# Mixture-of-experts stage: token rows placed and summed on TensorE, not through DRAM

## The chip, the cores and the metric

One core of a Trainium2 chip runs the whole program in one launch. The time is the device time of one execution in microseconds (us). TensorE (PE in the profile) multiplies, VectorE (DVE), ScalarE (ACT) and GpSimd (POOL) work elementwise, SyncE (SP) only issues DMAs; 16 DMA engines move data between DRAM and the on-chip memory (SBUF). TensorE writes its results to PSUM, from which the other engines read.

## The reference, cut to what matters

Two layers over 512 tokens of width 1024. Layer 0 mixes with an RWKV-7 and pooling mixer (mixer A), layer 1 with differential attention (mixer C), and each layer ends in a mixture of 32 SwiGLU experts of hidden width 512. Every token goes to two experts; its result is the weighted sum of both. All is float32.

```
for layer in range(2):
    x = x + mixer(rmsnorm(x, norm_mix[layer]))
    h = rmsnorm(x, norm_ffn[layer])                       # (512, 1024)
    group = argmax(softmax(h @ w_group + b_group))        # top 1 of 4 groups
    top2 of the 8 experts of the group; wts = softmax(top_v) * g_w
    xp = zeros((P, D)).at[dest].set(h[tok_s])             # rows sorted by expert
    yp = (silu(xb @ w_gate[e]) * (xb @ w_up[e])) @ w_down[e]   # block by block
    x = x + zeros((n_tok, D)).at[tok_s].add(yp[dest] * wt_s)
return rmsnorm(x, final_norm)
```

## The kernel before

Each of the five engines has a program of its own, written out by hand; semaphores join them. Tokens lie on partitions in four tiles of 128 (`x_sb[:, i, :]`, NT = 4), a row is 1024 wide (D). Each expert owns a block of 64 slots (TB); tokens that don't fit go to one of 15 extra blocks, run only if needed. In this input layer 1 needs one extra block and layer 0 none.

The stage of one layer, as `norm`, `router`, `experts` and `combine` of the engines write it:

- `norm` (VectorE and ScalarE) makes `hnT`, the normed tokens transposed, for the router's logits, and `rows_normed` (VectorE) makes `hn`, the normed tokens as rows.
- `router` (VectorE) picks two experts for each token and works out its slot for each choice, `sf` of 128x8, then writes it as an integer to `slot_ix` (the CAST at L1529).
- GpSimd scatters the rows of `hn` to the DRAM tensor `expert_rows` with eight indirect DMAs. ScalarE's queue brings back 64 rows of one expert at a time (`load_rows`). The DRAM rows must be zero where no token lands, so 16 MB of them are written with zeros during mixer A, from SyncE's queue.
- For each expert TensorE runs eight transposes of its 64 rows (L985, L987), then 16 pairs of passes for gate and up (`mm_in`, L994 on the lower 64 columns of the array's output and L995 on the upper 64; float32, eight chunks of the contraction, each in two passes), four transposes of the hidden values (L1000, L1002) and the down product (L1008). ScalarE makes the tanh (L1928) and the copies (L1934), VectorE the hidden values (L1549, L1552) and the output copy (L1555), and ScalarE's queue stores the 64 output rows to the DRAM tensor `expert_out`.
- At the end GpSimd gathers the two output rows of each token with eight indirect DMAs, and `combine` on VectorE (L1607) adds them to `x_sb` with their weights.

TensorE's order in one step is: hidden transposes of expert e-1, block transposes of e+1, gate/up of e, down of e-1. SyncE's queue loads the weights of the experts, 3 x 2.1 MB each, in order into six slots of SBUF, so up to two experts ahead; a slot's load starts when TensorE has finished with what was in it.

Two more places of the kernel serve as measures below: the products of mixer C in `fp32r`, a form of float32 that needs one pass (L731), and products of 64-row operands in mixer A (L759, L760) where one uses the lower half of the array's rows and the other the upper.

## Time and profile before

| what | value |
| --- | --- |
| time, median of 3 runs (least, most) | 1949.22 us (1936.96, 1956.58) |
| the profiled execution: time, span | 1943.18 us, 1941.6 us |
| busy: PE, DVE, ACT, POOL | 78%, 27%, 18%, 10% of the span |
| mean granted clock of TensorE | 0.882 of full speed |
| read from DRAM, written to it | 470.7 MB, 43.8 MB |
| first pass of gate/up, expert 0, layer 0 / layer 1 | 417.34 us / 1336.81 us |
| first pass of gate/up, expert 31, layer 0 / layer 1 | 937.48 us / 1857.02 us |

The 32 experts of a layer so take 520 us between the first and the last gate/up, twice; mixer A and the first router fill the 417 us before, mixer C and the second router the 399 us between the stages (from 937 to 1337, the end of layer 0's stage with them), and the end of the last stage and the final norm the last 85 us. The shares of busy time are averages over these parts; the stage itself has rows of its own below.

### The profile page before, as it was taken

The numbers are of one execution on the slowest core, as the hardware profiler recorded it, in microseconds if no ns is written. First come the engines' busy times: TensorE is split into PE (matmuls) and PEld (weight loads), VectorE is DVE, ScalarE is ACT, GpSimd is POOL, SyncE is SP. The second block draws the span as 40 slices with busy tenths as digits, with TensorE's granted clock in tenths as the row PEclk, the third lists the DMA queues.
The fourth block names the chain that finished last, engine by engine and source line by source line (L and its number), as shares of the span: only waits on it lengthen the run. The fifth ranks groups of instructions, "written<-read, shape, count | busy, mean of one in ns | idle before, by whom it ended". The sixth has DMA issues, their size and how long they took to land.

```text
span 1941.6 us, 24435 instructions
## 1 busy us (share of the span) xinstructions
PE 1510.6 (78%) x9856; PEld 841.4 (43%) x9856; DVE 516.4 (27%) x855; ACT 357.2 (18%) x770; POOL 189.2 (10%) x199
## 2 busy tenths in 40 slices
PE   6997789848777887878569987874788888777853
PEld 5675676513333333333257765652333333333321
DVE  3455535321111101111144456442011111011103
ACT  4632122200000000000032245420000000000001
POOL 3372131210000000000120001101000000000002
PEclk9998998968899888888889998896888988888986
DMA  8820001659999999999821230145999999999973
GB/s 277 311 66 23 4 3 32 265 185 365 398 397 395 398 402 396 406 402 396 330 97 59 71 130 1 44 173 200 374 403 398 400 401 397 394 402 398 399 293 136
DMA packets 80850, 515.53 MB, mean 266 GB/s; under 512 B 19594, under 2 KB 21130, under 8 KB 53835
## 3 DMA queue, kind: packets, MB, share of 16 engines
q1 hardware_dynamic: 55114, 455.97, 59.7%
q10 hardware_dynamic: 20624, 35.47, 5.5%
q0 software_dynamic: 5040, 23.07, 3.2%
q8 instruction: 53, 0.87, 0.2%
q14 instruction: 19, 0.15, 0.0%
HBM read 470.70 MB, written 43.78 MB: 265 GB/s over the span
## 4 chain that ended last, share of the span: by engine, by line
PE 54%; DMA 23%; DVE 8%; issue 8%; ACT 3%; POOL 2%; SPq 2%; ACTq 0%; DVEq 0%; POOLq 0%; PEldq 0%
PE bank_pair L994 20%; DMA second_slot<-in_moe_w_up 15%; PE bank_pair L731 13%; PE bank_pair L1008 8%; DMA first_slot<-in_moe_w_gate 4%; PE bank_pair L713 3%; DMA first_slot<-in_a_w_in 1%; DMA scratch<-expert_rows 1%; PE bank_pair L987 1%; SPq L653 1%; PE bank_pair L1000 1%; DVE stat L1656 1%; PE bank_pair L1169 1%; PE bank_pair L995 1%; POOL expert_rows L2174 1%
## 5 line engine op out<-in xcount | busy, mean ns | idle before, releaser
L994 PE MATMUL bank_pair<-first_slot,scratch 128*64 128x512 f32 x512 | 290.8, 733 | 124.7 <-issue 73.8
L994 PE MATMUL bank_pair<-shared_scratch,scratch 128*64 128x512 f32 x528 | 265.1, 661 | 74.0 <-issue 73.2
L995 PE MATMUL bank_pair<-second_slot,scratch 128*64 128x512 f32 x512 | 291.0, 733 | 0.0
L1549 DVE SCALAR_TENSOR_TENSOR small_scratch<-small_scratch,bank_pair 64x512 f32<-64x512 f32 x65 | 44.3, 681 | 910.5 <-ACT small_scratch L1928 910.5
L995 PE MATMUL bank_pair<-shared_scratch,scratch 128*64 128x512 f32 x528 | 265.9, 662 | 0.0
L994 PEld LDWEIGHTS bank_pair<-first_slot,scratch 128*64 128x64 f32 x512 | 82.5, 168 | 301.6 <-issue 248.6
L994 PEld LDWEIGHTS bank_pair<-shared_scratch,scratch 128*64 128x64 f32 x528 | 76.8, 151 | 221.0 <-issue 220.7
L1928 ACT ACTIVATE small_scratch<-bank_pair 64x512 f32<-64x512 f32 x65 | 38.4, 591 | 661.6 <-PE bank_pair L995 661.6
L1008 PE MATMUL bank_pair<-shared_scratch,small_scratch 128*64 128x512 f32 x528 | 119.1, 592 | 0.5 <-ACT small_scratch L1934 0.5
L1008 PE MATMUL bank_pair<-third_slot,small_scratch 128*64 128x512 f32 x512 | 116.2, 592 | 3.0 <-issue 3.0
L731 PE MATMUL bank_pair<-scratch_r,second_slot_r 128*128 128x512 f32 x288 | 93.5, 402 | 3.6 <-DVE scratch L1277 3.3
L985 PE MATMUL bank_pair<-cst,scratch 64*128 64x64 f32 x130 | 44.7, 426 | 63.9 <-DMA scratch<-expert_rows 62.3
L731 PE MATMUL bank_pair<-scratch_r,third_slot_r 128*128 128x512 f32 x256 | 87.0, 411 | 0.8 <-PE bank_pair L731 0.6
L1934 ACT ACTIVATE small_scratch<-bank_pair 128x256 f32<-128x256 f32 x65 | 25.0, 384 | 325.8 <-issue 318.0
L995 PEld LDWEIGHTS bank_pair<-second_slot,scratch 128*64 128x64 f32 x512 | 82.5, 168 | 0.0
L731 PE MATMUL bank_pair<-third_slot_r,scratch_r 128*128 128x512 f32 x256 | 81.0, 398 | 0.9 <-PE bank_pair L731 0.9
L995 PEld LDWEIGHTS bank_pair<-shared_scratch,scratch 128*64 128x64 f32 x528 | 76.8, 151 | 0.0
L2122 POOL TENSOR_TENSOR second_slot_r<-first_slot,second_slot_r 128x512 fp32r<-128x512 f32 x48 | 65.8, 1379 | 108.9 <-ACT second_slot_r L1739 108.4
L2195 POOL DMA_INDIRECT scratch<-expert_out,slot_ix x16 | 16.8, 1052 | 602.7 <-DMA expert_out<-scratch 556.6
L1008 PEld LDWEIGHTS bank_pair<-third_slot,small_scratch 128*64 128x64 f32 x512 | 43.5, 137 | 68.4 <-issue 68.4
L1555 DVE COPY scratch<-bank_pair 128x512 f32<-128x512 f32 x65 | 45.0, 692 | 103.6 <-PE bank_pair L1008 103.6
L1008 PEld LDWEIGHTS bank_pair<-shared_scratch,small_scratch 128*64 128x64 f32 x528 | 39.2, 137 | 74.1 <-issue 73.5
(307 smaller groups left out, 2230.5 us busy)
## 6 DMA issues: line engine op xcount, KB each, us to landing
shared_scratch<-in_moe_w_gate SPq DMA_DIRECT2D x32, 2048.0 KB, 16.1
shared_scratch<-in_moe_w_up SPq DMA_DIRECT2D x32, 2048.0 KB, 20.6
shared_scratch<-in_moe_w_down SPq DMA_DIRECT2D x32, 2048.0 KB, 9.4
third_slot<-in_moe_w_down SPq DMA_DIRECT2D x32, 2048.0 KB, 10.5
first_slot<-in_moe_w_gate SPq DMA_DIRECT2D x32, 2048.0 KB, 15.7
second_slot<-in_moe_w_up SPq DMA_DIRECT2D x32, 2048.0 KB, 20.3
scratch<-expert_rows ACTq DMA_DIRECT2D x65, 256.0 KB, 13.5
expert_out<-scratch ACTq DMA_DIRECT2D x130, 128.0 KB, 8.1
```

Source lines behind the costliest of these rows:

```text
L653: sp.dma_start(dst, src, allow_slow_non_contiguous=True).then_inc(s_vec, 16)
L713: ins = pe.matmul(out_of(h, s), l_of(h, s), r_of(h, s), start=True, stop=True)
L731: ins = pe.matmul(o_, l_, r_, start=(first and k == 0), stop=(last and k == 2))
L985: pe.matmul(XTB[:, 0:TB], cut[:, 0, :], ident[0:TB, 0:TB], start=True, stop=True)
L994: pe.matmul(o_[0:TB, :], xT[par][:, c, :], gate_w[:, c, :], start=(c == 0), stop=(c == NC - 1))
L995: ins = pe.matmul(o_[TB:2 * TB, :], xT[par][:, c, :], up_w[:, c, :], start=(c == 0), stop=(c == NC - 1))
L1008: ins = pe.matmul(YB[par][TB * half:TB * half + TB, :], hT[par][:, c, :], w[:, c, 512 * half:512 * half + 512], start=(c == 0), stop=(c == 3))
L1549: return dve.scalar_tensor_tensor(out=h1[par], in0=th[par], scalar=1.0, in1=GU[par][0:TB, :], op0=ALU.add, op1=ALU.mult)
L1555: return dve.tensor_copy(yrow[par], YB[par])
L1928: return act.activation(th[par], GU[par][0:TB, :], ACT.Tanh, scale=0.5)
L1934: return act.activation(hT[par], HTB[:, 0:4 * TB].rearrange("p (c t) -> p c t", c=4), ACT.Copy)
L2122: pool.tensor_tensor(aL[g % 4][:, 0:w], a_weights(g), aR[g % 4][:, 0:w], ALU.subtract).then_inc(s_clp, 1)
```

## The change

No expert row goes to DRAM any more. Each layer's tokens are split into two parts of which TensorE's one-pass form takes each whole: ScalarE makes `tok` (x times its norm factor) and `tokR`, the rounded value, and GpSimd the rest, `tokL = tok - tokR`. VectorE makes 0/1 columns for four experts at a time (`set_hot`: 128 tokens x 256 slots, a 1 where the token has the slot), and TensorE multiplies tokens by columns (`set_rows`, 16 products with 128x128 weights and 256 columns for a quarter of a set), which gives the transposed blocks of four experts directly. ScalarE copies them with the norm weight as a scale (`set_copy`). One quarter of the next set is made in each expert's step.

On the way back, the output of an expert is split in the same way (`eR` on ScalarE, `eL` on VectorE), VectorE makes 0/1 rows of the expert's 64 slots against the 512 tokens (`choices`), TensorE multiplies (`combined`, 4 products of 64 rows x 512 columns for each of the four token tiles), and VectorE adds the product to `x_sb` with the token's weight for this expert (`weighted`). For this the slots of all tokens are spread over all partitions once a layer (`slot_diag`, two products with ones, `slot_row`).

The indirect DMAs, the row loads and stores, the zero fill, `rows_normed` and the DMA of the norm weight's row go. `GU`, `HTB`, `YB`, `XTB` are one bank each (two pairs of banks go to `combined`), so gate/up of e+1 waits for the hidden values of e. The constants that the first DMA brings grow by 326 columns. In `norm`, ScalarE's squares and copies alternate. The loops run over eight experts instead of two.

```diff
+            def set_rows(p_, hot, bank_):
+
+                for h in range(2):
+                    for i in range(NT):
+                        for rest in range(2):
+                            ins = pe.matmul(bank_[:, SET * TB * h:SET * TB * h + SET * TB], (tokR, tokL)[rest][:, i, 2 * p_ + h, :], hot[:, i, :],
+                                            start=(i == 0 and rest == 0), stop=(i == NT - 1 and rest == 1))
                 return ins
...
+            def combined(par, i):
+
+                for rest in range(2):
+                    for half in range(2):
+                        r = slice(TB * half, TB * half + TB)
+                        ins = pe.matmul(bank_pair[2 + i % 2][:, half, :], chosen[par][r, P * i:P * i + P], (eR, eL)[rest][r, :], start=(rest == 0), stop=(rest == 1))
                 return ins
...
+                def rows_in(s, p_, odd):
+
+                    pe.wait_ge(s_sel, NT * (SETS * l + s + 1))
+                    if isinstance(s, int) and s == 0:
+                        if p_ == 0:
+                            pe.wait_ge(s_trl, NT * (l + 1))
+                        if p_ >= 2:
+                            pe.wait_ge(s_xr, B + p_ - 1)
+                        set_rows(p_, set_hot[0], (XTB, YB)[p_ % 2]).then_inc(s_xt, 1)
+                    else:
+                        pe.wait_ge(s_xr, B + SET * s + p_)
+                        set_rows(p_, set_hot[odd], XTB).then_inc(s_xt, 1)
...
-                def step(e, par, n, last=False):
-
-                    m = n if par == 1 else n - 1
-                    hidden_turned(e - 1, 1 - par)
-                    if not last:
-                        transposed(e + 1, 1 - par, m + 1)
-                    gate_up(e, par, n)
-                    down(e - 1, 1 - par, m)
-
+                def combine(e, par, tiles):
+
+                    pe.wait_ge(s_pick, 2 * (B + e + 1))
+                    pe.wait_ge(s_y0, B + e + 1)
+                    for i in tiles:
+                        if i >= 2:
+                            pe.wait_ge(s_add, 4 * (B + e) + i - 1)
+                        elif not (isinstance(e, int) and e == 0 and l == 0):
+                            pe.wait_ge(s_add, 4 * (B + e) + i - 1)
+                        combined(par, i).then_inc(s_cm, 1)
+
+                def step(o, j, first=False, ahead=True):
+
+                    e, n, par = 8 * o + j, 4 * o + j // 2, j % 2
+                    gate_up(e, j, n)
+                    if ahead:
+                        rows_in(2 * o + j // SET + 1, j % SET, (j // SET + 1) % 2)
+                    if not first:
+                        combine(e - 1, 1 - par, (0, 1))
+                    hidden_turned(e, par)
+                    down(e, par, n)
+                    if not first:
+                        combine(e - 1, 1 - par, (2, 3))
...
-                def rows_normed():
-                    dve.wait_ge(s_rstd, rstd_before(n) + 1)
-                    dve.wait_ge(s_rw, 80 * (n // 2 + 1))
-                    for i in range(NT):
-                        dve.scalar_tensor_tensor(out=hn[:, i, :], in0=x_sb[:, i, :], scalar=cols["rstd"][:, i:i + 1], in1=g_row, op0=ALU.mult, op1=ALU.mult).then_inc(s_hn, 1)
...
+            def first_rows(odd, i, set_, n=SET * TB):
+                return dve.tensor_scalar(set_hot[odd][:, i, 0:n], K("set_slots")[:, 0:n], set_slot[:, i, bass.ds(set_, 1)], None, ALU.is_equal)
+
+            def second_rows(odd, i, set_, n=SET * TB):
+                return dve.scalar_tensor_tensor(out=set_hot[odd][:, i, 0:n], in0=K("set_slots")[:, 0:n], scalar=set_slot[:, NT + i, bass.ds(set_, 1)], in1=set_hot[odd][:, i, 0:n],
+                                                op0=ALU.is_equal, op1=ALU.add)
...
+                for i in range(NT):
+                    own.next(first_rows(0, i, 0))
+                    second_rows(0, i, 0).then_inc(s_sel, 1)
+                dve.tensor_tensor(slot_diag.rearrange("p (m t) -> p m t", t=P), ident.unsqueeze(1).to_broadcast([P, 2 * NT, P]), sf.unsqueeze(2).to_broadcast([P, 2 * NT, P]), ALU.mult).then_inc(s_dg, 1)
...
+            def expert_rest(par):
+                return dve.tensor_tensor(eL, YB, eR, ALU.subtract)
+
+            def first_choice(par, block_):
+                return dve.tensor_scalar(chosen[par], slot_row[:, 0:T], K("slot_of_row")[:, bass.ds(block_, 1)], None, ALU.is_equal)
+
+            def second_choice(par, block_):
+                return dve.scalar_tensor_tensor(out=chosen[par], in0=slot_row[:, T:2 * T], scalar=K("slot_of_row")[:, bass.ds(block_, 1)], in1=chosen[par], op0=ALU.is_equal, op1=ALU.add)
+
+            def weighted(e, i):
+                return dve.scalar_tensor_tensor(out=x_sb[:, i, :], in0=bank_pair[2 + i % 2].rearrange("p a b -> p (a b)"), scalar=expert_wts[:, i, bass.ds(e, 1)], in1=x_sb[:, i, :],
+                                                op0=ALU.mult, op1=ALU.add)
...
+                def step(o, j, first=False, ahead=True):
+
+                    e, par = 8 * o + j, j % 2
+                    choices(e, par)
                     dve.wait_ge(s_th, B + e + 1)
                     if not (isinstance(e, int) and e <= 1):
-                        dve.wait_ge(s_h, B + e - 1)
+                        dve.wait_ge(s_ht, B + e - 1)
                     hidden1(par).then_inc(s_h1, 1)
                     dve.wait_ge(s_h1, B + e + 1)
-                    if not (isinstance(e, int) and e <= 1):
-                        dve.wait_ge(s_ht, B + e - 1)
                     hidden2(par).then_inc(s_h, 1)
-                    if not (isinstance(e, int) and e == 0):
-                        y0(e - 1, 1 - par, n if par == 1 else n - 1)
-
-                step(0, 0, 0)
-                step(1, 1, 0)
-                step(2, 0, 1)
-                with dve.Fori(1, EXPERTS // 2 - 1) as i:
-                    step(2 * i + 1, 1, i)
-                    step(2 * i + 2, 0, i + 1)
-                step(EXPERTS - 1, 1, EXPERTS // 2 - 1)
-                y0(EXPERTS - 1, 1, EXPERTS // 2 - 1)
+                    if not first:
+                        added(e - 1, (0, 1))
+                    if ahead:
+                        chosen_rows(o, j)
+                    if not first:
+                        added(e - 1, (2, 3))
+                    rest(e, par)
...
+                    dve.nop().then_inc(s_comb, 1)
...
+                for i in range(NT):
+                    act.activation(tok[:, i, :], x_sb[:, i, :], ACT.Copy, scale=cols["rstd"][:, i:i + 1]).then_inc(s_tok, 1)
+                    act.wait_ge(s_tok, NT * l + i + 1)
+                    act.activation(tokR_rows[:, i, :], tok[:, i, :], ACT.Copy).then_inc(s_hn, 1)
...
-                for k in range(2):
-                    for i in range(NT):
-                        pool.indirect_dma_start(out=xp, out_offset=bass.IndirectOffsetOnAxis(ap=slot_ix[:, k, i:i + 1], axis=0),
-                                                in_=hn[:, i, :], in_offset=None).then_inc(s_disp, 16)
-
+                for i in range(NT):
+                    pool.wait_ge(s_hn, 4 * (1 + 2 * l) + i + 1)
+                    pool.tensor_tensor(tokL_rows[:, i, :], tok[:, i, :], tokR_rows[:, i, :], ALU.subtract).then_inc(s_trl, 1)
...
-                def load_rows(e, par):
-                    act.dma_start(rows[par], xp[bass.ds(TB * e, TB), :]).then_inc(s_rows[par], 16)
...
+                def step(o, j, ahead=True):
+
+                    e, par = 8 * o + j, j % 2
+                    tanh(e, par)
+                    if ahead:
+                        rows_copied(o, j)
+                    hround(e, par)
+                    eround(e, par)
...
-                    for rows_, lo, hi in ZERO_PIECES[pieces:pieces + 3]:
-                        sp.dma_start(rows_[:, lo:hi], zeros[0:rows_.shape[0], 0:hi - lo]).then_inc(s_zrows, 16)
```

**TensorE, one expert's step.** In the kernel before (the names: `scratch` holds the rows, the blocks `xT` and the hidden values, `first_slot`, `second_slot`, `third_slot` and `shared_scratch` the weights, `cst` the identity; the line of "..." stands for the other seven pairs of gate and up):

```order
L1000 MATMUL bank_pair<-cst,scratch 128x64
L1002 MATMUL bank_pair<-cst,scratch 128x64 x3
L985 MATMUL bank_pair<-cst,scratch 128x64
L987 MATMUL bank_pair<-cst,scratch 128x64 x7
L994 MATMUL bank_pair<-shared_scratch,scratch 64x512
L995 MATMUL bank_pair<-shared_scratch,scratch 64x512
...
L1008 MATMUL bank_pair<-third_slot,small_scratch 64x512 x8
```

In the changed kernel, where L994 is now `set_rows`, L1011/L1012 gate and up, L1017/L1019 the hidden transposes, L1025 down and L1033 `combined` (`scratch_r` is `tokR`, `tokL`, `set_hot`, `eR` and `eL`, `small_scratch_r` the 0/1 rows):

```order
L1011 MATMUL bank_pair<-first_slot,scratch 64x512
L1012 MATMUL bank_pair<-second_slot,scratch 64x512
...
L994 MATMUL bank_pair<-scratch_r 128x256 x16
L1033 MATMUL bank_pair<-scratch_r,small_scratch_r 128x512 x8
L1017 MATMUL bank_pair<-cst,small_scratch 128x64
L1019 MATMUL bank_pair<-cst,small_scratch 128x64 x3
L1025 MATMUL bank_pair<-third_slot,small_scratch 64x512 x8
L1033 MATMUL bank_pair<-scratch_r,small_scratch_r 128x512 x8
```

The eight block transposes are gone; 16 products with 256 columns and 16 with 512 came in, and a step's hidden transposes and down are now those of the expert whose gate/up it has just done, with 24 of the new products between gate/up and the transposes.

**VectorE, one expert's step**, before (the first two rows end the router):

```order
L1545 TENSOR_TENSOR wts<-scratch 128x4
L1546 TENSOR_TENSOR wts<-wts,scratch 128x4
L1549 SCALAR_TENSOR_TENSOR small_scratch<-small_scratch,bank_pair 64x512
L1552 SCALAR_TENSOR_TENSOR scratch<-small_scratch,bank_pair 64x512
...
L1555 COPY scratch<-bank_pair 128x512
```

and changed (L1621, L1624 `choices`; L1627 `weighted`; L1500, L1503 `chosen_rows`; L1618 `rest`):

```order
L1621 TENSOR_SCALAR states_r<-scratch,cst 128x512
L1624 SCALAR_TENSOR_TENSOR states_r<-scratch,cst,states_r 128x512
L1612 SCALAR_TENSOR_TENSOR small_scratch<-small_scratch,bank_pair 64x512
L1615 SCALAR_TENSOR_TENSOR small_scratch<-small_scratch,bank_pair 64x512
L1627 SCALAR_TENSOR_TENSOR x_sb<-bank_pair,scratch,x_sb 128x1024 x2
L1500 TENSOR_SCALAR scratch_r<-cst,scratch 128x256
L1503 SCALAR_TENSOR_TENSOR scratch_r<-cst,scratch,scratch_r 128x256
L1627 SCALAR_TENSOR_TENSOR x_sb<-bank_pair,scratch,x_sb 128x1024 x2
L1618 TENSOR_TENSOR scratch_r<-bank_pair,scratch_r 128x512
```

The copy of the output is gone; nine instructions came in, of them the four on `x_sb` the longest.

**VectorE, the end of the router**, before (the slots go to `slot_ix`, which starts the scatter) and changed (L1585 gives `set_slot`, then eight instructions make the first set's columns, L1590 `slot_diag`):

```order
L1525 TENSOR_TENSOR scratch<-scratch 128x256
L1526 TENSOR_REDUCE scratch<-scratch 128x8
L1529 CAST slot_ix<-scratch 128x8
L1532 TENSOR_TENSOR scratch<-scratch,cst 128x480
L1533 TENSOR_REDUCE scratch<-scratch 128x15
L1534 TENSOR_SCALAR scratch<-scratch 128x15
```

```order
L1584 TENSOR_REDUCE scratch<-scratch 128x8
L1585 TENSOR_TENSOR scratch<-scratch,cst 128x184
L1500 TENSOR_SCALAR scratch_r<-cst,scratch 128x256
L1503 SCALAR_TENSOR_TENSOR scratch_r<-cst,scratch,scratch_r 128x256
...
L1590 TENSOR_TENSOR scratch<-cst,scratch 128x1024
L1592 TENSOR_TENSOR scratch<-scratch,cst 128x480
```

The write of `slot_ix` is gone; the columns of the first set, for which TensorE waits, stand ahead of the table of extra blocks.

## Rows read from the trace of the kernel before

**Rows 1.** windows: window's us, busy PE PEld DVE ACT POOL, clock, DMA share, GB/s
```profile
600.00:700.00 100.00, 82.51 (x372) 35.14 (x368) 12.39 (x18) 8.62 (x18) 0.00 (x0) 0.88 1.01 399
1850.00:1852.00 2.00, 2.00 (x12) 0.68 (x8) 0.60 (x2) 0.00 (x0) 0.00 (x0) 1.00 1.04 442
1858.00:1860.00 2.00, 2.00 (x8) 0.71 (x6) 0.00 (x0) 0.00 (x0) 0.00 (x0) 0.50 1.03 435
```

**Rows 2.** the chain that ended last, layer 1's experts (start, us, what)
```profile
1595.17 3.46 PE bank_pair L1008 x16
1599.68 20.01 DMA second_slot<-in_moe_w_up
```

**Rows 3.** timeline: first passes of expert 31 (layer 0), experts 0, 31 (layer 1)
```profile
937.48 1.09 PE L994 MATMUL bank_pair<-first_slot,scratch 128*64 128x512 f32 x1 [4.94 <-issue]
1336.81 1.11 PE L994 MATMUL bank_pair<-shared_scratch,scratch 128*64 128x512 f32 x1
1857.02 1.08 PE L994 MATMUL bank_pair<-first_slot,scratch 128*64 128x512 f32 x1 [4.31 <-issue]
```

**Rows 4.** timeline of one expert in layer 1, gate/up's last passes and VectorE
```profile
1610.44 0.59 PE L994 MATMUL bank_pair<-shared_scratch,scratch 128*64 128x512 f32 x1
1610.87 0.59 PE L994 MATMUL bank_pair<-shared_scratch,scratch 128*64 128x512 f32 x1
1612.88 0.69 DVE L1552 SCALAR_TENSOR_TENSOR scratch<-small_scratch,bank_pair 64x512 f32<-64x512 f32 x1
```

**Rows 5.** timeline, expert 31 of layer 1: transposes, copy, down
```profile
1868.94 0.68 PE L1000 MATMUL bank_pair<-cst,scratch 64*128 64x64 f32 x2
1869.46 0.50 PE L1002 MATMUL bank_pair<-cst,scratch 64*128 64x64 f32 x3
1869.78 1.12 ACTq L1970 DMA_DIRECT2D expert_out<-scratch  x2
1871.00 0.38 ACT L1934 ACTIVATE small_scratch<-bank_pair 128x256 f32<-128x256 f32 x1 [4.79 <-issue]
1871.48 1.08 PE L1008 MATMUL bank_pair<-third_slot,small_scratch 128*64 128x512 f32 x4 [1.52 <-issue]
```

**Rows 6.** TensorE's pitch elsewhere: timeline, and one row of the chain
```profile
1333.68 0.96 PE L987 MATMUL bank_pair<-cst,scratch 64*128 64x64 f32 x7
...
48.55 0.59 PE L759 MATMUL bank_pair<-scratch,small_scratch 64*128 64x512 f32 x1
48.55 0.59 PE L760 MATMUL bank_pair<-scratch,small_scratch 64*128 64x512 f32 x1
48.97 0.59 PE L759 MATMUL bank_pair<-scratch,small_scratch 64*128 64x512 f32 x1
```

**Rows 7.** the chain in mixer C's projections
```profile
1067.90 11.14 PE bank_pair L731 x48
```

**Rows 8.** VectorE beside GpSimd, and alone: timeline in mixer A
```profile
112.59 1.79 POOL L2127 TENSOR_TENSOR scratch<-scratch,third_slot 128x512 f32<-128x512 f32 x1
113.15 1.27 DVE L1308 COPY shared_scratch<-shared_scratch 128x8 f32<-128x8 f32 x1
121.42 0.16 DVE L1308 COPY shared_scratch<-shared_scratch 128x8 f32<-128x8 f32 x1
```

**Rows 9.** timeline, layer 1's router: VectorE's first and last step
```profile
1302.95 0.74 DVE L1479 SCALAR_TENSOR_TENSOR scratch<-bank_pair,vec,small_scratch 128x36 f32<-128x36 f32 x4
1314.85 0.17 DVE L1529 CAST slot_ix<-scratch 128x8 int32<-128x8 f32 x1
```

**Rows 10.** costliest groups by form (busy, mean ns, idle before)
```profile
L1623 DVE SCALAR_TENSOR_TENSOR scratch<-x_sb,vec,bank_pair 128x1024 f32<-128x1024 f32 x4 | 5.1, 1280 | 1.4 <-POOLq L2112 1.4
```

**Rows 11.** timeline after layer 0's experts: first squares, last transposes
```profile
972.83 1.06 ACT L1751 ACTIVATE scratch<-x_sb 128x1024 f32<-128x1024 f32 x1 [8.49 <-DVE x_sb L1607]
986.26 5.31 PE L699 MATMUL bank_pair<-cst,scratch 128*128 128x128 f32 x29 [1.21 <-DVE scratch L1617]
```

**Rows 12.** waits, 0 to 130 us (total, times, longest)
```profile
ACT second_slot_r L1739 <- DMA first_slot<-in_a_w_in: 5.3, 1, 5.3
```

## What the change is expected to do

> **What bounds the kernel now.** I read the windows first, then the chain of waits, then the timeline of single experts.
>
> The windows of the stage show what it waits for: over 100 us of layer 0's experts all 16 DMA engines are busy (share 1.01) at 399 GB/s, while PE is busy 82.5 us of the 100 at a mean granted clock of 0.88 [rows 1]. An expert costs 3 x 2.097 MB of weights and 64 x 1024 rows in and out, 0.52 MB: 6.81 MB, at 399 GB/s 17.1 us. The timeline agrees: gate/up of expert 31 of layer 1 begins at 1857.02, of expert 0 at 1336.81 [rows 3]: 520.2 us for 31 steps, **16.78 us a step**; layer 0's is 937.48 less 417.34, 520.1. The chain says the same in another way: a down product of 3.46 us, then 20 us of waiting for a weight DMA [rows 2]. Late in the stage, where no more rows are loaded, the weights alone come at 442 and 435 GB/s [rows 1]: 6.29 MB in 14.2 to 14.5 us. At 399 GB/s they would take 15.8.
>
> So the rows' traffic costs up to 2 us a step, and taking it away lets a step fall to about 14.5 us if TensorE can follow. Whether it can is the question, for the change gives TensorE 32 products more per step.
>
> **TensorE's step after the change**, all at the full clock:
> - gate/up, 16 pairs of passes at a pitch of 0.43 us [rows 4]: 6.87.
> - `set_rows`, 16 products of 256 columns, each with weights of its own. The one-pass form takes 11.14/48 = 0.232 us for 512 columns [rows 7], so 0.116 for 256; the eight block transposes, with weights of 128 columns and little to stream, have a pitch of 0.96/7 = 0.137 [rows 6], which is the weights' own time. I take 0.13: 2.1 us. Low end 16 x 0.116 = 1.86; high end, if load and stream come one after the other, 16 x 0.253 = 4.0.
> - `combined`, 16 products of 512 columns over 64 rows, lower and upper half in turn. In mixer A such pairs start together at 48.55 and the next at 48.97 [rows 6], so pairs do run beside each other: 8 x 0.232 = 1.86 at the least, 16 x 0.232 = 3.7 if in this form they don't. I take 8 x 0.26 = 2.1, near the row that shows pairs.
> - the hidden transposes and the copy, for which TensorE now waits, since down is of the same expert: 1.02 for the four transposes (1868.94 to 1869.96), 0.38 for the copy, two hand-overs of 0.07 [rows 5]: 1.53. In the rows the copy starts 1 us later because a store is being issued on ScalarE's queue ahead of it (ACTq, 1.12); ScalarE issues no DMA here any more.
> - down, 16 passes: 3.46 [rows 2].
> - hand-overs: 0.15.
>
> Sum: 6.87 + 2.1 + 2.1 + 1.53 + 3.46 + 0.15 = **16.2 us**. That is above what the DMA queues need at either rate (14.5 to 15.8), so the stage turns from bound by DMA to bound by TensorE, and a step falls only from 16.78 to 16.2.
>
> Two waits could lengthen it. Hidden values of e are ready 2.27 us after gate/up's last passes end (last passes start 1610.87 and take a pitch of 0.43, second VectorE instruction ends 1613.57 [rows 4]); TensorE now does `set_rows` and half of `combined`, 2.1 + 1.05 = 3.15 us, in between, so it doesn't wait. If rows were made faster than I think, this cover shrinks by as much, and at 0.9 us less the wait would begin. VectorE has four adds of 1.28 [rows 10], two hidden steps and `rest` of about 0.69 each [rows 4], `choices` and `chosen_rows` on 512 and 256 columns, which I put at 1.1 and 0.5 by the same row: 8.8, and with its hand-overs up to 9.8 us a step of 16.2. The longest path through it (adds 2 and 3 of e-1, `rest` of e, `choices`, hidden values of e+1) has some 6 us of slack, since gate/up of e+1 stands between.
>
> Per layer 31 x (16.2 - 16.78) = -18.0; **two layers -36.0**.
>
> **The heads of the stages.** Before, VectorE's router runs from 1302.95 to 1315.02 [rows 9], then scatter, row load and the block transposes take until 1336.81 [rows 3]: 21.8 us for the way through DRAM. All of that goes. In its place come, after the same router: the first set's columns, eight instructions of 256 columns, 3.3 by the row of 0.69 for 512 [rows 4]; `set_rows` for four quarters, 64 products, 64 x 0.13 = 8.3 and 2 more at the low clock after the pause: 10.3; spreading the slots, two float32 products and a copy, 1.7. That is 15.3, with hand-overs 16.2. `rows_normed` no longer stands ahead of the router: -1.2. But GpSimd's four subtractions now run while VectorE is in the router. Beside a GpSimd instruction of 1.79 us, a VectorE copy of 128x8 took 1.27 instead of 0.16 [rows 8]: it waited for the end of the other. A subtraction is twice as wide as that one, which may itself have been held up: I put it at 2.6 us, 4 x 2.6 = 10.4 in all, and take 8.5 of it as lost (bounds: 0, if the engines hardly meet, and 14, four times 3.6). Sum: 16.2 - 1.2 + 8.5 - 21.8 = +1.7 at layer 1; layer 0 has the same terms, and I take 0.9 more for its way through DRAM before: +0.8. **+2.5** together; without the lock it would be -14.5.
>
> The Trainium skill, "SBUF — State Buffer", section "Who interferes with whom", says that a VectorE instruction with two SBUF inputs and a GpSimd instruction that reads SBUF exclude each other for a whole instruction. The copy row agrees that there is such a block; by the rule the router's instructions with one input would pass; were they a third, the loss would be an estimated 5.7 instead of 8.5 and the sum 1881.
>
> **The tails.** Layer 0, from the start S of gate/up of expert 31 (937.48 [rows 3]) to the transposes of the next norm (986.26 [rows 11]): 48.8 us. After: gate/up 6.87, no rows, half of `combined` 1.05, hidden values ready at 9.1, transposes, copy and down 5.0, the other half 1.05: S + 15.2; two adds 2.6 and `rest` 0.7: 18.5; `combined` of expert 31 and its four adds, 5.8: S + 24.3. The squares follow. Between the first square (972.83) and the transposes lie 13.4 us before [rows 11], in which each tile waits for two adds of 1.28; with all four tiles done at once I take 11.2: S + 35.5, so **-13.3**. The stores, the gathers and their waits are what goes. Layer 1, S to the end of the span: 84.6 us (1941.6 less 1857.0). The same 13.3 less what its one extra block changes: a row store and load go, 64 products of 64 columns (8.3), eight copies and four adds in series (5.1) come, in all +4.1: **-9.2**.
>
> **Mixer A.** The zero fill is 16 MB beside the input weights. In the first 130 us only one wait of ScalarE for such a load shows, 5.3 us [rows 12], and PE is busy meanwhile; I take -0.9, and +0.4 for the wider constants: **-0.5**, with 0 to -5.3 as the bounds.
>
> **Sum**: -36.0 + 2.5 - 13.3 - 9.2 - 0.5 = -56.5. From the profiled execution's 1943.2: **1887 us**. The median of the three runs, 1949.2, lies 6.0 above that execution, which the range has to take in. About 1% is what a measurement of this kernel can tell from no change: its three runs lie 1% apart.
>
> **The rivals.**
> A, the forecast: a step of 15.8 to 16.8 us on TensorE. With the tails' and heads' bounds (each 5 us) its own range is 1850 to 1925. Chance 0.57.
>
> B, faster than that: the lock doesn't bite (-17), or the new products run at their low ends (a step of 16.2 - 0.24 - 0.24 = 15.7 us: 62 x 0.5 = -31). Both: 1887 - 48 = **1839**. For it speaks that the low ends come from rows of the same one-pass form; against it, that the block transposes show the weights' time above the stream's, and that at 15.8 us a step the weights at 399 GB/s would hold it. Chance 0.21.
>
> C, slower than before: the weight load of each product is exposed behind the stream of the one before. The 128-column load has a pitch of 0.137 [rows 6] and the stream 0.116; one after the other they make 0.253 a product, 4.0 for a quarter: +1.9 a step, 18.1 us, 1887 + 62 x 1.9 = **2005**. Or `combined` doesn't pair, +1.6 a step: 1986. The other terms being -20.5, the change turns slower than before once a step passes 16.78 + 20.5/62 = 17.11 us, 0.9 above my sum. Against C: the 48 products of mixer C load new weights each time over all rows and have a pitch of 0.232, the stream of 512 columns alone [rows 7]. Chance 0.09.
>
> The Trainium skill, "TensorE: Matmul & The Clock Gate", Part 3, section "The mechanism", reports from traces that weight loads overlap running products only where their row groups differ; here all of `set_rows` uses all rows, which would be C. The row of mixer C speaks against it: 0.232 where load and stream in series would be above 0.34.
>
> D, slower as well: the clock. With PE at work all the time it is granted 1.00, and after a gap 0.50 [rows 1]; a pass then takes up to twice as long. In a step bound by TensorE the only gap is the one of half a microsecond at the copy; should the clock fall for it once a step, as now for the wait of 3 to 5 us, it costs about 2.1 us: 2020. Against it: before, clocks fell after gaps of several us. Chance 0.06.
>
> E, between: a step of 16.8 to 17.3, because the small extras add up: 1925 to 1955, no change. Chance 0.07.
>
> **How the numbers follow.** The likeliest is A: 1887. Range 1835 to 1965: it holds A, E and most of B, and leaves out C, D and the far end of B. Faster by over 1% than the median (under 1930): A, B less a few hundredths, 0.76; within 1%: E and the edges of A, 0.09; slower: C, D, 0.15.
>
> **What would show it.** In the profile of the changed kernel: DMA share in the stage near 0.9 at 390 GB/s instead of 1.01, PE busy near 97% at a clock of 1.00, a step of 16.2 between the first gate/up passes of neighbouring experts; 16 `set_rows` in 2.1 us, 8 `combined` in 1.05; VectorE's router longer by 8 us beside four subtractions. Wrong would be: a wait of the hidden transposes for VectorE, products at a pitch of 0.25, a granted clock under 0.95 in the stage, or weights still waited for, which would mean that 400 GB/s is a limit that the rows had nothing to do with.

## The result: slower, 2021 us

| | before | changed |
| --- | --- | --- |
| time, median (least, most) | 1948.08 us (1936.96, 1956.58) | 2021.17 us (2018.35, 2023.5) |
| profiled execution: time, span | 1943.18, 1941.6 us | 2018.35, 2016.4 us |
| mean granted clock | 0.882 | 0.943 |
| read from DRAM, written to it | 470.7, 43.8 MB | 444.4, 2.1 MB |

The ratio is 1.038, with an interval of 1.032 to 1.043: 73 us more, where 56 less were forecast. The time lies outside the range, beside rival C (2005).

**The stage is bound by TensorE now, as forecast, but at 18.13 us a step.** The windows of the stage (window's us, busy PE, PEld, DVE, ACT, POOL, clock, DMA share, GB/s), to be read against [rows 1]:

```profile
600.00:700.00 100.00, 97.40 (x471) 51.66 (x473) 50.00 (x63) 12.64 (x26) 0.00 (x0) 1.00 0.90 352
```

The DMA engines are at 0.90 at 352 GB/s instead of 1.01 at 399, TensorE is busy for 97 us in 100, at the full clock. In the chain that ended last, DMA fell from 23% to nothing (part 4 of the profile's page, by engine):

```profile
PE 83%; DVE 9%; issue 3%; ACT 2%; SPq 1%; POOL 1%; DVEq 0%; DMA 0%; ACTq 0%; PEldq 0%; POOLq 0%
```

One expert's step in the timeline of TensorE (start, us, what), against the terms of the forecast:

```profile
659.04 0.64 PE L1011 MATMUL bank_pair<-first_slot,scratch 128*64 128x512 f32 x1
...
666.06 4.14 PE L994 MATMUL bank_pair<-scratch_r 128*128 128x256 f32 x16
670.12 1.20 PE L1033 MATMUL bank_pair<-scratch_r,small_scratch_r 64*128 64x512 f32 x8
671.16 0.45 PE L1017 MATMUL bank_pair<-cst,small_scratch 64*128 64x64 f32 x2
...
672.47 3.65 PE L1025 MATMUL bank_pair<-third_slot,small_scratch 128*64 128x512 f32 x16 [0.52 <-issue]
676.05 1.20 PE L1033 MATMUL bank_pair<-scratch_r,small_scratch_r 64*128 64x512 f32 x8
677.18 0.64 PE L1011 MATMUL bank_pair<-shared_scratch,scratch 128*64 128x512 f32 x1
```

Differences of starts give the terms: gate/up 7.02 us (forecast 6.87), **`set_rows` 4.06 (2.1)**, half of `combined` 1.04, hidden transposes and copy 1.31 (1.53), down 3.58 (3.46), the other half of `combined` 1.13 (both 2.17; forecast 2.1). The sum is 18.14 where 16.2 was forecast. The one term makes 1.96 of that difference, the others cancel: 16 products at a pitch of 0.254 us instead of 0.13.

**Where the 74.8 us of the spans come from.** First passes of gate/up for experts 0 and 31 of both layers, against [rows 3]:

```profile
425.37 0.64 PE L1011 MATMUL bank_pair<-shared_scratch,scratch 128*64 128x512 f32 x1
980.86 0.64 PE L1011 MATMUL bank_pair<-first_slot,scratch 128*64 128x512 f32 x1
1374.27 0.64 PE L1011 MATMUL bank_pair<-shared_scratch,scratch 128*64 128x512 f32 x1
1929.73 0.64 PE L1011 MATMUL bank_pair<-first_slot,scratch 128*64 128x512 f32 x1
```

| stretch | before | changed | difference | forecast |
| --- | --- | --- | --- | --- |
| start to expert 0, layer 0 | 417.3 | 425.4 | +8.0 | +0.3 |
| 31 steps, layer 0 | 520.1 | 555.5 | +35.4 | -18.0 |
| expert 31 to the norm's transposes, layer 0 | 48.8 | 35.3 | -13.5 | -13.3 |
| from there to expert 0, layer 1 | 350.6 | 358.1 | +7.5 | +1.7 |
| 31 steps, layer 1 | 520.2 | 555.5 | +35.3 | -18.0 |
| expert 31 to the end, layer 1 | 84.6 | 86.7 | +2.1 | -9.2 |

The tail of layer 0 came out to 0.2 us (ScalarE's first square and the transposes, against [rows 11]), but by luck, for two errors of 3 us cancel:

```profile
1008.06 1.06 ACT L1865 ACTIVATE scratch<-x_sb 128x1024 f32<-128x1024 f32 x1 [4.44 <-DVEq L1726]
1016.19 5.31 PE L705 MATMUL bank_pair<-cst,scratch 128*128 128x128 f32 x29 [1.03 <-DVE scratch L1732]
```

The first square stands 27.2 us behind the start of expert 31's gate/up (980.86), where 24.3 was forecast; expert 31's down product alone took 5.3 us for 3.46. From that square to the transposes it is 8.1 us, where 11.2 was forecast.

Of the 31 steps, 27 take 18.13 (the first 16.1, as nothing is combined in it). The last three have no `set_rows` left, yet take 15.5, 17.2 and 17.2 us and not 14.1, for two reasons that one view shows:

```profile
972.92 0.68 PE L1017 MATMUL bank_pair<-cst,small_scratch 64*128 64x64 f32 x2 [1.01 <-DVE small_scratch L1615]
974.46 5.35 PE L1025 MATMUL bank_pair<-shared_scratch,small_scratch 128*64 128x512 f32 x16 [0.52 <-issue]
```

TensorE waits 1.01 us for the hidden values, since the cover of `set_rows` is gone. In the second and the third of these steps the down product behind the wait also takes 5.3 us instead of 3.6, at a lower clock (0.57 is granted over the four us from 1941 on, in expert 31 of layer 1); in the first, 15.5 us long, it still takes 3.6.

**The head of layer 1.** The block of VectorE by GpSimd is there as forecast:

```profile
1334.75 9.31 POOL L2294 TENSOR_TENSOR scratch_r<-scratch,scratch_r 128x1024 fp32r<-128x1024 f32 x4 [7.48 <-ACT scratch_r L2074]
1337.17 2.28 DVE L1549 TENSOR_SCALAR scratch<-scratch 128x16 f32<-128x16 f32 x1
1344.57 0.29 DVE L1557 TENSOR_TENSOR scratch<-scratch 128x128 f32<-128x128 f32 x1
1356.95 15.67 PE L994 MATMUL bank_pair<-scratch_r 128*128 128x256 f32 x64 [8.18 <-DVE scratch_r L1503]
```

Four subtractions fill 9.31 us; beside them a 128x16 step of the router takes 2.28 us, behind them a 128x128 one 0.29. Four steps of the router in turn took 2.1 to 2.4 us, each until about the end of a subtraction. The router takes 1333.08 to 1353.5 instead of 1302.95 to 1315.0: 8.3 us lost, forecast 8.5. Then 64 products take 15.67 us instead of 10.3. The 5.4 us between, in each head, are the same pitch again. From the first norm copy on VectorE to expert 0 the heads grew by 5.1 us in layer 0 and 5.6 in layer 1; the other 2.9 of the first stretch lie in mixer A ahead of it, which the change hardly touches and whose end varied from 367.6 to 377.6 us between the kernels of this study.

### The profile page after: what moved, and what is told of

The parts are those of the page before. It is cut to its first block, busy times and chain, and to the rows that moved or that the text cites. A ratio compares the mean times of both kernels' runs of the same rounds, so it can differ in the third digit from the quotient of the medians.

```text
span 2016.4 us, 28215 instructions
## 1 busy us (share of the span) xinstructions
PE 1805.1 (90%) x11407; PEld 1118.2 (55%) x11407; DVE 943.7 (47%) x1365; ACT 436.5 (22%) x924; POOL 169.5 (8%) x175
## 3 DMA queue, kind: packets, MB, share of 16 engines
q0 software_dynamic: 432, 6.29, 0.8%
## 4 chain that ended last, share of the span: by engine, by line
PE 83%; DVE 9%; issue 3%; ACT 2%; SPq 1%; POOL 1%; DVEq 0%; DMA 0%; ACTq 0%; PEldq 0%; POOLq 0%
PE bank_pair L1011 22%; PE bank_pair L737 13%; PE bank_pair L994 13%; PE bank_pair L1025 12%; PE bank_pair L1033 7%; PE bank_pair L719 3%; PE bank_pair L1017 1%; PE bank_pair L1019 1%; SPq L664 1%; DVE stat L1771 1%; PE bank_pair L1003 1%; PE bank_pair L1246 1%; PE bank_pair L1226 1%; PE bank_pair L972 1%; PE bank_pair L1215 1%
## 5 line engine op out<-in xcount | busy, mean ns | idle before, releaser
L1627 DVE SCALAR_TENSOR_TENSOR x_sb<-bank_pair,scratch,x_sb 128x1024 f32<-128x1024 f32 x260 | 321.8, 1279 | 336.8 <-PE bank_pair L1033 336.3
L994 PEld LDWEIGHTS bank_pair<-scratch_r 128*128 128x128 f32 x1024 | 250.9, 337 | 62.0 <-issue 45.4
L994 PE MATMUL bank_pair<-scratch_r 128*128 128x256 f32 x1024 | 262.4, 411 | 16.3 <-DVE scratch_r L1503 16.3
L1011 PE MATMUL bank_pair<-shared_scratch,scratch 128*64 128x512 f32 x528 | 236.4, 601 | 1.9 <-ACT scratch L2059 1.9
L1012 PE MATMUL bank_pair<-shared_scratch,scratch 128*64 128x512 f32 x528 | 236.4, 601 | 0.0
L1012 PE MATMUL bank_pair<-second_slot,scratch 128*64 128x512 f32 x512 | 226.5, 596 | 0.0
L1011 PE MATMUL bank_pair<-first_slot,scratch 128*64 128x512 f32 x512 | 226.5, 595 | 0.0
L1011 PEld LDWEIGHTS bank_pair<-shared_scratch,scratch 128*64 128x64 f32 x528 | 70.2, 138 | 148.4 <-issue 148.4
L1011 PEld LDWEIGHTS bank_pair<-first_slot,scratch 128*64 128x64 f32 x512 | 67.7, 137 | 139.0 <-issue 139.0
L1025 PE MATMUL bank_pair<-shared_scratch,small_scratch 128*64 128x512 f32 x528 | 126.7, 623 | 17.3 <-issue 15.6
L1025 PE MATMUL bank_pair<-third_slot,small_scratch 128*64 128x512 f32 x512 | 123.7, 626 | 16.6 <-issue 16.6
L2053 ACT ACTIVATE scratch<-bank_pair,vec 128x256 f32<-128x256 f32 x128 | 53.6, 470 | 236.1 <-PE bank_pair L994 236.1
L1033 PE MATMUL bank_pair<-scratch_r,states_r 64*128 64x512 f32 x512 | 79.1, 427 | 7.3 <-DVE scratch_r L1618 5.5
L1025 PEld LDWEIGHTS bank_pair<-shared_scratch,small_scratch 128*64 128x64 f32 x528 | 43.2, 142 | 76.2 <-issue 76.2
L1025 PEld LDWEIGHTS bank_pair<-third_slot,small_scratch 128*64 128x64 f32 x512 | 42.5, 143 | 74.0 <-issue 74.0
L1033 PE MATMUL bank_pair<-scratch_r,small_scratch_r 64*128 64x512 f32 x528 | 79.5, 419 | 2.9 <-DVE x_sb L1627 1.5
```

Source lines behind the costliest of these rows:

```text
L994: ins = pe.matmul(bank_[:, SET * TB * h:SET * TB * h + SET * TB], (tokR, tokL)[rest][:, i, 2 * p_ + h, :], hot[:, i, :], start=(i == 0 and ...
L1011: pe.matmul(o_[0:TB, :], x_[:, c, :], gate_w[:, c, :], start=(c == 0), stop=(c == NC - 1))
L1012: ins = pe.matmul(o_[TB:2 * TB, :], x_[:, c, :], up_w[:, c, :], start=(c == 0), stop=(c == NC - 1))
L1025: ins = pe.matmul(YB[TB * half:TB * half + TB, :], hT[par][:, c, :], w[:, c, 512 * half:512 * half + 512], start=(c == 0), stop=(c == 3))
L1033: ins = pe.matmul(bank_pair[2 + i % 2][:, half, :], chosen[par][r, P * i:P * i + P], (eR, eL)[rest][r, :], start=(rest == 0), stop=(rest = ...
L1627: return dve.scalar_tensor_tensor(out=x_sb[:, i, :], in0=bank_pair[2 + i % 2].rearrange("p a b -> p (a b)"), scalar=expert_wts[:, i, bass. ...
```

## The experiments

Theory S: a weight load whose columns don't lie in a row is slow by itself, and sets the pitch. Theory L (rival C): the load, 0.137 us, isn't hidden behind the stream of the product before, 0.116. Both make 0.25. Experiments 2 to 6, 10 and 11 are one run each, and 2, 3, 4, 10 and 11 leave out a part of the work; of these the pitches and steps are read.

**1. Weight columns in a row.** ScalarE writes the tokens so that `set_rows` reads 128 neighbouring floats.

```diff
-        tokR, tokL = (S2r[...].rearrange("p (i q c) -> p i c q", i=NT, c=NC) for k in range(2))
+        tokR, tokL = (S2r[...].rearrange("p (i c q) -> p i c q", i=NT, c=NC) for k in range(2))
-                    act.activation(tok[:, i, :], x_sb[:, i, :], ACT.Copy, ...)
+                    act.activation(tok[:, i, :].rearrange("p (c q) -> p q c", c=NC), x_sb[:, i, :].rearrange("p (q c) -> p q c", c=NC), ACT.Copy, ...)
```

> One edit to the changed kernel: the tokens are written with the eight interleaved features of a chunk apart, so that the 128 columns of weights of each set_rows product lie in a row in SBUF instead of 8 floats apart; the result is the same. Theory S (stride): a weight load of 128 strided columns takes 0.25 us and sets the pitch of 0.254; in a row it falls to 0.13 to 0.14, a step from 18.13 to about 16.2 us (unless the weight DMAs hold it), the first 64 products of a layer from 15.7 to 8.4: 28 x 1.93 x 2 + 2 x 7.3 = 123 less, about 1900 us. Theory L (load and stream one after the other, 0.137 + 0.116): the pitch stays 0.25, the step 18.13, the time 2021.

**1889.25 us** (1886.03 to 1892.6), ratio to the kernel before 0.968 (0.964 to 0.973): 132 us less than the change, and faster than both kernels. The step:

```profile
667.73 2.18 PE L994 MATMUL bank_pair<-scratch_r 128*128 128x256 f32 x16
669.84 1.20 PE L1033 MATMUL bank_pair<-scratch_r,small_scratch_r 64*128 64x512 f32 x8
```

`set_rows` 2.11 us, a pitch of 0.132; the step, 16.17. The groups of weight loads (busy, mean ns of one), of the change and of this kernel:

```profile
L994 PEld LDWEIGHTS bank_pair<-scratch_r 128*128 128x128 f32 x1024 | 250.9, 337 | 62.0 <-issue 45.4 <-DVE scratch_r L1503 16.6
```

```profile
L994 PEld LDWEIGHTS bank_pair<-scratch_r 128*128 128x128 f32 x1024 | 128.6, 195 | 62.0 <-issue 45.4 <-DVE scratch_r L1503 16.6
```

The clock tells the two layouts apart as well. In both kernels the first 64 products of layer 1's stage begin at a granted clock of 0.50 and end at 1.00. With columns 8 floats apart they start 0.240 us apart at either clock; in a row it is 0.214 us at 0.50 and 0.120 at 1.00. So the slow load doesn't get faster with TensorE's clock.

**2 and 3. Half the columns streamed**, weights 8 floats apart and in a row.

```diff
-                            ins = pe.matmul(bank_[:, SET * TB * h:SET * TB * h + SET * TB], ..., hot[:, i, :],
+                            ins = pe.matmul(bank_[:, SET * TB * h:SET * TB * h + w_], ..., hot[:, i, 0:w_],
```

> The changed kernel, but the 16 set_rows products of a step stream 128 columns instead of 256 (half of the blocks are left out; the first set of a layer is whole). Theory S: the pitch stays at 0.25, for the load sets it. Theory L: 0.137 + 0.058 = 0.195, a step of 17.2.

> Both edits together: weights in a row, and 128 columns instead of 256 (half of the blocks left out). Theory S: a pitch of 0.06 to 0.13, whatever a load in a row takes by itself. Theory L: 0.195 again. If the stream of 256 columns set the pitch in the first kernel of this group, it shows here as a lower pitch.

TensorE, 8 apart and then in a row:

```profile
650.63 4.09 PE L994 MATMUL bank_pair<-scratch_r 128*128 128x128 f32 x16
654.65 2.07 PE L1033 MATMUL bank_pair<-scratch_r,small_scratch_r 64*128 64x512 f32 x8
657.91 5.12 PE L1025 MATMUL bank_pair<-third_slot,small_scratch 128*64 128x512 f32 x16 [0.52 <-issue]
```

```profile
665.28 2.00 PE L994 MATMUL bank_pair<-scratch_r 128*128 128x128 f32 x16
667.21 1.20 PE L1033 MATMUL bank_pair<-scratch_r,small_scratch_r 64*128 64x512 f32 x8
```

8 apart, 16 products still take 4.02 us, 0.251 each, at the full clock but for the last half microsecond: with half the stream nothing is gained, where L expects 0.195, so load and stream don't add. In a row they take 1.93, 0.121. Theory L is out, and S stands. The first of the two took 2098 us, more than the change: its step is 20.5 us, since the clock is no longer granted in full (the window's clock is 0.84):

```profile
600.00:700.00 100.00, 97.39 (x421) 52.03 (x419) 43.68 (x55) 12.08 (x25) 0.00 (x0) 0.84 0.79 305
```

The combine products behind `set_rows` take 2.07 us instead of 1.20, down 5.12 instead of 3.65. The second took 1846 us, with steps of 16.0. How many extra blocks run depends on the data, so the totals of kernels that leave work out tell little; their steps tell what is asked here.

**4. A light step**: what the weight DMAs allow.

```diff
-                for c in range(NC):
+                for c in range(0, NC, 2):
...
-                    for i in range(NT):
+                    for i in range(n_):          # n_ = 1 in a step's set_rows
```

> The changed kernel with TensorE's step made light: gate/up over every second chunk (8 pairs of passes instead of 16) and set_rows over one token tile (4 products instead of 16); the rest is left out. TensorE then needs about 12 us a step, so the weight DMAs must set it. If the rows' traffic was what kept the weights from 435 GB/s, a step takes 6.29 MB / 435 = 14.5 us; if about 395 GB/s is what this stage gets in any case, it takes 15.9 to 16.1, and the step of 16.2 that I forecast was at the limit of the DMAs too.

```profile
600.00:700.00 100.00, 81.73 (x387) 40.56 (x387) 61.53 (x77) 16.87 (x35) 0.00 (x0) 0.97 1.01 427
```

Steps of 14.69 us, 427 GB/s at a share of 1.01: 6.29 MB / 427 = 14.7. The rows' traffic was what kept the weights down, and the DMAs leave 1.5 us a step below 16.17.

**5 and 6. Two and four floats apart.** The tokens' layout alone differs (four apart: a=2, b=4), and `set_rows` reads it accordingly:

```diff
-                    act.activation(tok[:, i, :], x_sb[:, i, :], ACT.Copy, ...)
+                    act.activation(tok[:, i, :].rearrange("p (a q b) -> p q a b", a=4, b=2), x_sb[:, i, :].rearrange("p (q a b) -> p q a b", a=4, b=2), ACT.Copy, ...)
```

> The changed kernel with the tokens laid out so that the 128 weight columns of a set_rows product lie 2 floats apart (in the change 8, in the first kernel of this study 1); the result is the same. If any stride makes the load slow, the pitch is 0.25 and a step 18.1 us; if the distance in bytes counts, it lies near that of the row, 0.131.

> The same with the weight columns 4 floats apart. By the first theory again 0.25; by the second between 0.131 and 0.254.

Two, then four apart:

```profile
650.42 2.19 PE L994 MATMUL bank_pair<-scratch_r 128*128 128x256 f32 x16
652.54 1.21 PE L1033 MATMUL bank_pair<-scratch_r,states_r 64*128 64x512 f32 x8
```

```profile
662.21 4.01 PE L994 MATMUL bank_pair<-scratch_r 128*128 128x256 f32 x16
666.14 1.20 PE L1033 MATMUL bank_pair<-scratch_r,small_scratch_r 64*128 64x512 f32 x8
```

16 products take 2.12 us two floats apart, a pitch of 0.132 and the step 16.20 (1892.5 us), and 3.93 four apart, 0.246 and 18.05 (2013.6 us). With 1 and 8 apart that makes 0.132, 0.132, 0.246, 0.254: no slope but an edge between 8 and 16 bytes, so that theory S holds from 16 bytes on and not for every stride. The Trainium skill, "SBUF — State Buffer", section "Door 1: The DMA port swizzle", says in a note that SBUF is read in lines of 16 bytes and that at least two accesses must fall into a line to hide its latency. The four pitches agree with that: two columns fall into 16 bytes at 8 bytes' distance, one at 16 and at 32. The same note of the Trainium skill says that float32 can be strided by 4 elements for free, and with that the pitch at 4 floats, 0.246, doesn't agree; here the measurement decides. That lines of 16 bytes are the cause is argued from the edge's place; the runs show the edge.

**7. GpSimd's subtractions gone**, on the kernel with weights in a row.

```diff
-                    pool.tensor_tensor(tokL_rows[:, i, :], tok[:, i, :], tokR_rows[:, i, :], ALU.subtract)
+                    dve.scalar_tensor_tensor(out=tokL[:, i, :, :], in0=x_sb[:, i, :].rearrange("p (q c) -> p c q", c=NC), scalar=cols["rstd"][:, i:i + 1], in1=tokR[:, i, :, :], op0=ALU.mult, op1=ALU.subtract)
```

> The kernel with weights in a row, and in the head of the stage GpSimd's four subtractions gone: ScalarE rounds x times its factor at once, ahead of the logits' copy, and VectorE makes the rest in four instructions of about 1.28 us ahead of the router; the result is the same. Theory: the router's 20.1 us (11.9 in the kernel before) are a block by GpSimd; they fall to 12, while the four instructions put the router's start back by 4 to 5: 3 to 4 us less a layer, 7 in all, 1882. Rival: the router's slow instructions have another cause, and the time rises by 8 to 10.

**1888.03 us**, no difference from 1889.25 that a measurement can tell; 1882 was expected. VectorE in layer 0's router, with GpSimd's subtractions and without:

```profile
385.16 0.74 DVE L1537 SCALAR_TENSOR_TENSOR scratch<-bank_pair,vec,small_scratch 128x36 f32<-128x36 f32 x4 [9.09 <-PE bank_pair L976]
405.85 0.35 DVE L1500 TENSOR_SCALAR scratch_r<-cst,scratch 128x256 fp32r<-128x256 f32 x1
```

```profile
388.92 8.00 DVE L1537 SCALAR_TENSOR_TENSOR scratch_r<-x_sb,vec,scratch_r 128x1024 fp32r<-128x1024 f32 x4 [8.02 <-PE bank_pair L972]
396.83 0.74 DVE L1541 SCALAR_TENSOR_TENSOR scratch<-bank_pair,vec,small_scratch 128x36 f32<-128x36 f32 x4
409.23 0.35 DVE L1500 TENSOR_SCALAR scratch_r<-cst,scratch 128x256 fp32r<-128x256 f32 x1
```

The router's first to last step fell from 20.7 to 12.4 us: it was the block, in this kernel of 8.3 us. But the four instructions, which read `x_sb` 8 floats apart, took 2.0 us each and not 1.28 as the rows that read neighbouring floats, and gave it back. From the norm's first copy to expert 0 the head is 46.9 us instead of 47.3.

**8 and 9. The gap ahead of down.** Eight moves the combine products of the third tile ahead of down; nine also puts those of the first two ahead of `set_rows`.

```diff
+                    if not first:
+                        combine(e - 1, 1 - par, (0, 1))        # 9 only: ahead of rows_in
                     hidden_turned(e, par)
+                    if not first:
+                        combine(e - 1, 1 - par, (2,))
                     down(e, par, n)
-                        combine(e - 1, 1 - par, (2, 3))
+                        combine(e - 1, 1 - par, (3,))
```

> The kernel with weights in a row, with the combine products of the third token tile moved ahead of down, into the 0.52 us in which TensorE waits for the copy of the hidden values. If TensorE sets the step, it falls from 16.17 to about 15.65, by 0.52 x 61 = 32 us, to 1857; the light step showed the weight DMAs at 14.69, so they don't yet stand in the way. Rival: the products wait there for VectorE's add of the first tile, which comes 3.6 us after gate/up, and the step stays at 16.2.

> The kernel with weights in a row, with TensorE's order changed once more: the combine products of the first two token tiles stand ahead of set_rows, and those of the third tile in the gap ahead of down. VectorE's add of the first tile then begins right behind the hidden values (2.0 us after gate/up) and ends at 3.3, and TensorE comes to the third tile at 4.0: no wait is left there. The step falls by the 0.52 us of the gap to about 15.65, 61 x 0.52 = 32 us less than 1889, 1858; the DMAs' 14.69 is still below. Rival: the copy's gap is filled but the products ahead of it come late for another reason (hidden values, the bank), and the step stays at 16.2.

Eight: 1895.2 us (ratio 0.969), a step of 16.26. The rival was right: TensorE waits for VectorE's add (idle before, in brackets) and no longer for the copy.

```profile
655.85 0.73 PE L1033 MATMUL bank_pair<-scratch_r,states_r 64*128 64x512 f32 x4 [0.40 <-DVE x_sb L1629]
656.51 3.65 PE L1025 MATMUL bank_pair<-shared_scratch,small_scratch 128*64 128x512 f32 x16
```

Nine: **1881.62 us**, ratio 0.964 (0.959 to 0.969), a step of 16.03, PE busy 99.98 us in 100. No wait is left, and yet 0.14 of the 0.52 us came, not all:

```profile
652.42 1.20 PE L1033 MATMUL bank_pair<-scratch_r,states_r 64*128 64x512 f32 x8
653.54 2.17 PE L994 MATMUL bank_pair<-scratch_r 128*128 128x256 f32 x16
655.64 0.68 PE L1017 MATMUL bank_pair<-cst,small_scratch 64*128 64x64 f32 x2
...
657.18 3.65 PE L1025 MATMUL bank_pair<-shared_scratch,small_scratch 128*64 128x512 f32 x16
660.76 0.73 PE L1033 MATMUL bank_pair<-scratch_r,states_r 64*128 64x512 f32 x4
```

`combined` now comes in three pieces of 1.12, about 0.5 and 0.67 us, 2.3 in all where two made 2.17, and hidden transposes and third tile together 1.54. That the pieces lose time where one kind of product follows another is what these differences suggest; no run took it apart.

**10 and 11. Plain float32.** Is the slow load one of the one-pass form? Both stream 64 columns, a quarter; eleven also has the weights in a row.

```diff
-        tokR, tokL = (S2r[...
+        tokR, tokL = (S2[...              # set_hot too; hot[:, i, 0:64]
```

> The changed kernel with tokens and 0/1 columns kept in plain float32 instead of the one-pass form, weight columns 8 floats apart as in the change, and 64 columns streamed (three quarters of the blocks are left out). A float32 product is two passes. If the slow load belongs to the stride in any format, the pitch of a product is twice 0.25, 0.50 us; if it belongs to stride and one-pass form together, it is about 0.25, as in the next kernel.

> The same in plain float32 with 64 columns streamed (three quarters of the blocks are left out), but with the weight columns in a row. Both theories: a pitch of about 0.25 a product, two loads of 0.12 to 0.13. What counts is the difference to the kernel with the columns 8 floats apart.

```profile
669.45 7.88 PE L994 MATMUL bank_pair<-scratch 128*128 128x64 f32 x32
```

```profile
656.42 3.79 PE L994 MATMUL bank_pair<-scratch 128*128 128x64 f32 x32
```

32 passes take 7.81 us 8 floats apart, 0.244 each, and 3.72 in a row, 0.116. It is the stride in either form. In ten the granted clock falls from 1.00 to 0.50 at 672.8, amid the 32 passes, and their starts stay 0.24 us apart.

**12. All of it**, with weights two floats apart.

> What the study points to, in one kernel with the same result as the change: weight columns 2 floats apart (which ScalarE writes in 1.19 us a tile instead of the 2.04 that it needs for a row), the third tile's combine products in the gap, and GpSimd's subtractions gone, their work done by VectorE in 16 instructions of 128x256. Theory: a step of 16.05 as with the order alone, and in each layer's head the router at 12.4 us instead of 20.7 against about 5 us for the 16 instructions: 3 to 4 us a layer less than the 1882 of that kernel, 1874. Rival: writes and reads at 8 bytes in VectorE cost as much as at 32 (2.06 us a tile), and the time stays at 1882.

**1878.63 us**, ratio 0.963 (0.958 to 0.968), the lowest median of the study, though its interval and that of nine overlap, and above the 1874 expected; its step is 16.05.

```profile
380.52 6.42 DVE L1542 SCALAR_TENSOR_TENSOR scratch_r<-x_sb,vec,scratch_r 128x256 fp32r<-128x256 f32 x16 [8.03 <-PE bank_pair L972]
386.86 0.73 DVE L1547 SCALAR_TENSOR_TENSOR scratch<-bank_pair,vec,small_scratch 128x36 f32<-128x36 f32 x4
399.25 0.35 DVE L1502 TENSOR_SCALAR scratch_r<-cst,scratch 128x256 fp32r<-128x256 f32 x1
```

The rest of the tokens takes VectorE 6.4 us, the router 12.4, and the head from the norm's first copy 44.5 us in layer 0 and 44.3 in layer 1, where the kernel of experiment 1 had 47.3 and 47.5: about 3 a layer, of the 3 to 4 expected.

## Why the prediction was wrong, point by point

**The step that failed is the `set_rows` term**, "I take 0.13: 2.1 us. Low end 16 x 0.116 = 1.86; high end, if load and stream come one after the other, 16 x 0.253 = 4.0." It measured 4.06, at the high end, and not by the mechanism given for it. I took the weights' own time from the pitch of the block transposes, whose operand also has its columns 8 floats apart; a cost of the stride was so put at nothing, and the prediction doesn't mention it. (That row stands at a granted clock of 0.50, though the sum is meant at the full clock; at the full clock the transposes start 0.11 us apart.) The trace of before had rows against it. Of the same block, with the same strided operand, the first chunk is a plain product (L985, two passes) and the other seven are transposes (L987). In the kernel before, weight loads by form (busy, mean ns of one) and the timeline:

```profile
L987 PEld LDWEIGHTS bank_pair<-cst,scratch 64*128 64x128 f32 x455 | 65.9, 223 | 0.0
L985 PEld LDWEIGHTS bank_pair<-cst,scratch 64*128 64x128 f32 x130 | 35.6, 321 | 65.2 <-issue 48.0 <-DMA scratch<-expert_rows 17.3
```

```profile
1632.83 0.45 PE L985 MATMUL bank_pair<-cst,scratch 64*128 64x64 f32 x1
1633.11 0.40 PE L985 MATMUL bank_pair<-cst,scratch 64*128 64x64 f32 x1
1633.35 0.92 PE L987 MATMUL bank_pair<-cst,scratch 64*128 64x64 f32 x7
```

The two passes of L985 start 0.28 us apart, the transposes 0.13 by the row's length. Between the passes run other products here, but [rows 5] shows the same with none between: two plain passes of the hidden values (L1000, columns 4 floats apart) take 0.52 us, 0.26 each, and the transposes behind them (L1002) start 0.10 to 0.12 apart, at a granted clock of 1.00. In these rows a transpose with strided weights is fast, a plain product with strided weights is not, and `set_rows` is a plain product. I read the row of seven because it was the longer one.

**Rival C** had the time (2005) at 0.09 and the wrong cause; the row of mixer C that I set against it shows weights in a row and so said nothing on a stride. The rule of the Trainium skill, "TensorE: Matmul & The Clock Gate", Part 3, "The mechanism", on row groups would give C as well; but with weights in a row the pitches over all 128 rows are 0.121 for 128 columns and 0.132 for 256, below the 0.195 and 0.253 of load and stream in series, so the runs don't agree with it. What bore on the case was the note on lines in the Trainium skill, "SBUF — State Buffer", above; with the 0.25 measured here the sum is 1887 + 62 x 1.9 = 2005. A pitch of 0.25 was among the signs of being wrong that the prediction named.

**What held.** With that one term repaired (experiment 1) the step is 16.17 for a forecast 16.2, 31 steps take 500.4 us against 502.2, the whole 1889 against 1887. That the whole comes so near is partly luck: the span of that kernel is 51.1 us shorter than before's, where 56.5 was forecast; its 62 steps gave 3.4 us more than forecast and its last tail 7.3 less. The turn from DMA-bound to TensorE-bound; the DMAs' floor (14.5 forecast, 14.69); the cover of the hidden values (3.15 us against 2.27, no wait in a full step); the pairing of the combine products; the block by GpSimd (8.5 and 8.3; the row of 2.28 us is of a step with one SBUF input, so such steps were held too, and the 5.7 that the prediction gives if they pass did not come). The tail of layer 0 (-13.3 and -13.5) held as a sum only.

**What was off besides.** The tail of layer 1: forecast -9.2, +2.1 in the change and -1.9 with weights in a row. The extra block's 64 products, forecast 8.3 us, took 15.5 us in the change (the chain's row below); with weights in a row still 13.9, at a granted clock of 0.50 where the forecast took the full one; the window row below shows it:

```profile
1959.11 15.49 PE bank_pair L1003 x64
```

```profile
1838.00:1850.00 12.00, 12.00 (x58) 12.00 (x58) 0.00 (x0) 0.00 (x0) 0.00 (x0) 0.50 0.00 0
```

The head of a stage: 64 products forecast 10.3 with a start at the low clock, 15.67 in the change and 9.1 with weights in a row. Mixer A: no gain from the zero fill's removal shows (forecast -0.5, by nothing more than one wait of 5.3 us).

**Rival D**, a clock that falls once a step, had 0.06. In the change it comes only in the last three experts of a layer, 29 to 31, behind a wait of 1.0 us; the half-microsecond gap of every step does not bring it on. But experiment 2 shows it over the whole stage, with a fall in each step.

## What to carry to other kernels

A price for a weight load has to come from a product of the same kind with the same layout of its columns: group loads by form and look for the row with the same stride before taking the nearest pitch. Where a product takes as weights an on-chip slice with a stride of 16 bytes or more, let the engine that writes it put the columns beside each other, or in pairs; here two edited lines were worth 132 us, and decided whether a change that removes all the row traffic is 3.8% slower or 3.2% faster. When an engine becomes the bound, its small terms count 62 times: sum them to 0.1 us and ask of each what is late if it becomes shorter.

## What the runs showed of the hardware that I had not expected

- The pitch of products that each load 128 weight columns: 0.12 to 0.13 us at 4 and 8 bytes from column to column, 0.246 and 0.254 at 16 and 32; 0.116 (4 bytes) and 0.244 (32 bytes) per pass in plain float32. The slow pitch is the same at a granted clock of 0.50 and of 1.00 (0.240), the fast one is not (0.214 and 0.120).
- Less work can be slower: streaming 128 instead of 256 columns behind the same slow loads left the products' time at 4.0 us and brought the granted clock of the stage from 1.00 to 0.84, and the step from 18.13 to 20.5 us. With weights in a row the same cut left it full (a step of 16.0).
- 64 products of 64 columns kept TensorE busy for 12 of 12 us at a granted clock of 0.50: busy in the profile and a full clock are two things.
- Strided access costs ScalarE and VectorE too: writing 1024 floats, each 128 floats from the one before (experiment 1), took ScalarE 2.04 us instead of 1.13; in pairs 1.18, in fours (experiment 6) 1.13. Reading floats 8 apart took VectorE 2.0 us, where instructions of the same kind and size on neighbouring floats take 1.28.
